# Four layer norms between matrix products: rows centred on two engines, shifts regrouped, weight stripes taken in row groups

### What is the reference?

```python
def layer_norm(x, g, b):
    xf = x.astype(jnp.float32)
    mu = jnp.mean(xf, axis=-1, keepdims=True)
    var = jnp.mean(jnp.square(xf - mu), axis=-1, keepdims=True)
    return ((xf - mu) * lax.rsqrt(var + LN_EPS) * g + b).astype(x.dtype)
...
for layer in range(DEPTH):
    ...
    xp = layer_norm(ALPHA * xp + mix_p, ln_mix_g[layer], ln_mix_b[layer])
    xs = layer_norm(ALPHA * xs + mix_s, ln_mix_g[layer], ln_mix_b[layer])
    ...
    xp = layer_norm(ALPHA * xp + f_p, ln_ffn_g[layer], ln_ffn_b[layer])
    xs = layer_norm(ALPHA * xs + f_s, ln_ffn_g[layer], ln_ffn_b[layer])
```

### What was edited?

VectorE subtracts the mean from rows 3 to 7 of each half itself, between its other steps; GpSimd keeps rows 0 to 2 and does all its sums of the second half before it centres there. The residual shifts of rows 2 to 7 are all issued behind full stripes 1 to 3 (2, 3, 4, then 5, 6, then 7). The low parts of the next product's stripes are made earlier in the norm. In the first token half TensorE takes stripes 0 and 1 with rows 0 to 4, then the sums of the second half, then both stripes with rows 5 to 7, then stripes 2 and 3; the second half goes stripe by stripe as before. GpSimd's 2 MB load of `w1` waits until eight stripes of in1 are done.

```diff
+def centred_at(r, h, m):
+    return (6 * r + 3 * h + m if m < 3 else 10 * r + 5 * h + m - 3) + 1
...
+            po.wait_ge(pieces, PB["in1"] + 8)
             po.dma_start(w1, A["w1"]).then_inc(w1_in, 16)
...
             def halves_first(name, r, rhs):
...
+                    if h == 0:
+                        for s in range(2):
+                            pe.wait_ge(w_lo, PB[name] + (s + 1))
+                            for k in range(5):
+                                pe.wait_ge(ln_x, rows_at(r, 0, k))
+                                part(s, 0, k)
+                        norm_sums(r, 1)
+                        for k in range(5, KC):
+                            pe.wait_ge(ln_x, rows_at(r, 0, k))
+                            for s in range(2):
+                                part(s, 0, k)
+                    for s in range(0 if h else 2, 4):
...
-                out_high(0, 0)
+                out_high(0, 0, 1)
                 if full == 4:
                     square(5, 1)
-                out_high(0, 1)
                 next_high(0)
                 out_high(0, 2, 3)
+                next_high(1)
                 if full == 4:
                     square(6, 1)
-                out_high(0, 4, 5)
+                out_high(0, 4)
                 square(7, 1)
-                next_high(1)
-                out_high(0, 6)
+                out_high(0, 5, 6, 7)
                 next_high(2)
-                out_high(0, 7)
+                next_high(3)
                 moments(1)
                 deviation(1)
-                next_high(3)
                 out_high(1, *range(KC))
...
+                def center(h, m):
+                    ve.wait_ge(ln_delta, 2 * r + h + 1)
+                    ve.tensor_tensor(y[:, m, TOK[h]], y[:, m, TOK[h]], ln_row(r, 0)[:, TOK[h]], ALU.subtract).then_inc(ln_cen, 1)
...
-                        shifted(2)
-                        shifted(3)
-                    if m >= 2:
-                        shifted(m + 2)
+                    if 1 <= m < 4:
+                        for k in ((2, 3, 4), (5, 6), (7,))[m - 1]:
+                            shifted(k)
                 if full == 4:
                     lo(*next_piece(name, 4))
                     add(4, 0)
-                    shifted(6)
                     lo(*next_piece(name, 5))
                     add(5, 0)
-                    shifted(7)
...
                 inverse(0)
                 scaled(0, 0)
+                center(0, 3)
+                scaled(0, 1)
+                out_low(0, 0)
                 if full == 4:
                     add(5, 1)
-                scaled(0, 1)
-                out_low(0, 0)
+                center(0, 4)
                 scaled(0, 2)
                 out_low(0, 1)
+                center(0, 5)
                 next_low(0)
                 scaled(0, 3)
                 out_low(0, 2)
+                next_low(1)
                 if full == 4:
                     add(6, 1)
+                center(0, 6)
                 scaled(0, 4)
                 out_low(0, 3)
+                add(7, 1)
+                center(0, 7)
                 scaled(0, 5)
                 out_low(0, 4)
-                add(7, 1)
...
-                next_low(1)
+                next_low(2)
+                next_low(3)
                 variance(1)
-                next_low(2)
                 inverse(1)
-                for m in range(KC + 1):
+                scaled(1, 0)
+                for m in range(1, KC + 1):
+                    if m + 2 < KC:
+                        center(1, m + 2)
                     if m < KC:
                         scaled(1, m)
-                    if m:
-                        out_low(1, m - 1)
-                    if m == 2:
-                        next_low(3)
+                    out_low(1, m - 1)
...
-                if full == 4:
-                    center(0, 0, 1, 2)
-                    add_rows(1, 4)
-                    center(0, 3, 4, 5)
-                    add_rows(1, 5)
-                    center(0, 6, 7)
-                    add_rows(1, 6)
...
-                center(1, *range(KC))
+                center(0, 0, 1, 2)
+                for m in range(full, KC - 1):
+                    add_rows(1, m)
+                center(1, 0, 1, 2)
```

More of the change, by code:

```diff
@@ L305, in build @@
         hist_in = sem("hist_in")
-        ln_sum, ln_mean, ln_sq, ln_var, ln_std, ln_rs, ln_nrm, ln_x = (
-            sem(n) for n in ("ln_sum", "ln_mean", "ln_sq", "ln_var", "ln_std", "ln_rs", "ln_nrm", "ln_x"))
+        ln_sum, ln_mean, ln_cen, ln_sq, ln_var, ln_std, ln_rs, ln_nrm, ln_x = (
+            sem(n) for n in ("ln_sum", "ln_mean", "ln_cen", "ln_sq", "ln_var", "ln_std", "ln_rs", "ln_nrm", "ln_x"))
         ln_first, ln_shift_sum, ln_shift, ln_z01, ln_w = (
@@ L1444, in halves_first, with part @@
             def halves_first(name, r, rhs):
-                for h in range(2):
-                    pe.wait_ge(half_added, halves_added(r, h, FULL[r] if h == 0 else KC - 1))
-                    for s in range(4):
+                def part(s, h, k):
+                    for w_part, v_part in ((0, 0), (0, 1), (1, 0)):
+                        mm = pe.matmul(ps[:, 2 * s + h, 0:HT], split[s][w_part][:, k * 128:(k + 1) * 128], rhs(k)[v_part][:, TOK[h]],
+                                       start=k == 0 and w_part + v_part == 0, stop=k == KC - 1 and w_part == 1)
+                    return mm
@@ new lines, in halves_first @@
+                for h in range(2):
+                    if h:
+                        pe.wait_ge(half_added, halves_added(r, 1, KC - 1))
+                    else:
+                        pe.wait_ge(half_added, halves_added(r, 1, 5) if FULL[r] == 4 else halves_added(r, 0, KC - 1))
+                        for s in range(2):
+                            pe.wait_ge(freed[s], SB[name])
+                    if h == 0:
[7 more added lines that the diff above has]
+                            pe.wait_ge(ln_x, rows_at(r, 0, k))
+                            for s in range(2):
+                                part(s, 0, k)
+                    for s in range(0 if h else 2, 4):
@@ L1449, in halves_first @@
                         if h == 0:
                             pe.wait_ge(w_lo, PB[name] + (s + 1))
[L1451 to L1456, removed]
@@ L1457, in halves_first @@
-                        mm = half_stripe(2 * s + h, s, KC, rhs, h, True, True, ready, between)
+                        for k in range(KC):
+                            if h and s == 0:
+                                pe.wait_ge(ln_x, rows_at(r, 1, k))
+                            mm = part(s, h, k)
                         if h:
@@ L2176, in scaled @@
                 def scaled(h, m):
-                    ve.wait_ge(ln_cen_pool, rows_at(r, h, m))
+                    ve.wait_ge(ln_cen_pool if m < 3 else ln_cen, centred_at(r, h, m))
                     ve.scalar_tensor_tensor(out=y[:, m, TOK[h]], in0=y[:, m, TOK[h]], scalar=K["ln_g"][:, 8 * r + m:8 * r + m + 1],
                                             in1=ln_row(r, 1)[:, TOK[h]], op0=ALU.mult, op1=ALU.mult).then_inc(ln_nrm, 1)
+                def center(h, m):
+                    ve.wait_ge(ln_delta, 2 * r + h + 1)
+                    ve.tensor_tensor(y[:, m, TOK[h]], y[:, m, TOK[h]], ln_row(r, 0)[:, TOK[h]], ALU.subtract).then_inc(ln_cen, 1)
                 def out_low(h, m):
```

### Where does the old version spend its time?

The page is one execution under the profiler, slowest core; times in us unless marked ns, Lnnn a source line. Parts: engine busy times, 40 slices in busy tenths (PEclk is TensorE's granted clock), DMA queues, the critical chain, the costliest instruction groups (busy, mean ns, idle before and its releaser), DMA issues.

```text
span 1870.6 us, 34969 instructions
## 1 busy us (share of the span) xinstructions
PE 1768.9 (95%) x13058; PEld 1589.3 (85%) x13058; DVE 1022.8 (55%) x1536; ACT 694.5 (37%) x1271; POOL 402.6 (22%) x644
## 2 busy tenths in 40 slices
PE   8999998999999998998888899898979999999997
PEld 8999888999999998997555667575669899999997
DVE  3366577544443546325888664655646754454445
ACT  3222124333332223232777644443443433333213
POOL 0006235000000223002000444444516200000114
PEclk9999789999999999998999999998999999999999
DMA  6221121222222223224000287867742222222222
GB/s 260 90 68 57 35 109 60 102 90 85 83 90 88 89 66 135 90 76 134 1 1 1 92 294 234 281 202 258 255 137 89 74 82 86 90 90 88 86 85 77
DMA packets 90930, 206.24 MB, mean 110 GB/s; under 512 B 13354, under 2 KB 52811, under 8 KB 90067
## 3 DMA queue, kind: packets, MB, share of 16 engines
q1 hardware_dynamic: 73026, 145.00, 23.7%
q0 software_dynamic: 16800, 54.76, 8.6%
q10 hardware_dynamic: 1008, 5.16, 0.7%
HBM read 188.10 MB, written 16.76 MB: 110 GB/s over the span
## 4 chain that ended last, share of the span: by engine, by line
PE 81%; DVE 11%; issue 3%; ACT 2%; DMA 2%; POOL 0%; SPq 0%; DVEq 0%; ACTq 0%; POOLq 0%
PE ps L1424 54%; PE ps L1439 5%; PE ps L764 3%; PE ps L765 3%; PE ps L767 2%; PE ps L876 2%; PE ps L768 2%; PE ps L696 2%; PE ps L710 1%; DVE rest L1133 1%; DVE piece_parts L1954 1%; DVE slots L2179 1%; DMA slots<-in_slc_v 1%; PE ps L686 1%; DVE x_parts L2187 1%
## 5 line engine op out<-in xcount | busy, mean ns | idle before, releaser
L1424 PE MATMUL ps<-x_parts,piece_parts 128*128 128x272 f32 x5952 | 759.5, 290 | 8.4 <-DVE x_parts L1968 7.9
L1424 PEld LDWEIGHTS ps<-x_parts,piece_parts 128*128 128x128 f32 x5952 | 754.3, 190 | 11.6 <-DVE piece_parts L1954 7.9
L1954 DVE TENSOR_TENSOR piece_parts<-ring,piece_parts 128x1024 fp32r<-128x1024 f32 (+1 forms) x200 | 256.1, 1286 | 242.1 <-ACT piece_parts L1722 237.7
L1722 ACT ACTIVATE piece_parts<-ring 128x1024 fp32r<-128x1024 f32 (+1 forms) x200 | 205.7, 1032 | 159.0 <-DMA ring<-in_w_down 99.1
L1424 PE MATMUL ps<-big_parts,piece_parts 128*128 128x272 f32 x1568 | 251.6, 293 | 6.4 <-DVE big_parts L1288 6.4
L1424 PEld LDWEIGHTS ps<-big_parts,piece_parts 128*128 128x128 f32 x1568 | 220.0, 192 | 8.5 <-issue 8.1
L986 ACT ACTIVATE chunk_hi<-slots 128x512 fp32r<-128x512 f32 x128 | 78.8, 628 | 155.3 <-PE ps L767 155.3
L1172 DVE TENSOR_TENSOR slots_low<-slots,chunk_hi 128x512 fp32r<-128x512 f32 x128 | 86.3, 690 | 69.3 <-ACT chunk_hi L986 68.9
L1424 PE MATMUL ps<-hidden_parts,piece_parts 128*128 128x272 f32 x592 | 122.1, 288 | 0.0
L764 PE MATMUL ps<-chunk_hi,x_parts 128*128 128x512 f32 x256 | 104.1, 407 | 2.9 <-ACT chunk_hi L986 2.8
L2429 POOL COPY slots<-slots 128x2 f32 (+1 forms) x44 | 9.3, 212 | 447.2 <-ACT slots L1913 446.9
(11 more groups left out here) (324 smaller groups left out, 2347.2 us busy)
## 6 DMA issues: line engine op xcount, KB each, us to landing
ring<-in_w_up SPq DMA_DIRECT2D x88, 512.0 KB, 3.5
ring<-in_w_in SPq DMA_DIRECT2D x48, 512.0 KB, 3.5
ring<-in_w_down SPq DMA_DIRECT2D x32, 512.0 KB, 3.5
slots<-in_cmp_k SPq DMA_DIRECT2D x128, 128.0 KB, 4.5
slots<-in_cmp_v POOLq DMA_DIRECT2D x128, 128.0 KB, 2.5
slots<-in_slc_k SPq DMA_DIRECT2D x128, 128.0 KB, 3.2
slots<-in_slc_v POOLq DMA_DIRECT2D x96, 128.0 KB, 4.4
ring<-in_w_out SPq DMA_DIRECT2D x16, 512.0 KB, 3.5
```

The lines of the kernel that those rows point to most:

```text
L1424: mm = pe.matmul(ps[:, 2 * psum_set + h, 0:HT], split[slot][w_part][:, k * 128:(k + 1) * 128], rhs(k)[v_part][:, TOK[h]], start=start and ...
L1722: act.activation(split[s][0][:, 0:size], raw[s][:, 0:size], ACT.Copy).then_inc(w_hi, 1)
L1954: ve.tensor_tensor(split[s][1][:, 0:size], raw[s][:, 0:size], as_f32(split[s][0][:, 0:size]), ALU.subtract).then_inc(w_lo, 1)
```

### How fast was the old version?

| what | value |
|---|---|
| median of three runs | 1873.73 us (1870.28 to 1876.12) |
| the profiled execution's own time | 1872.11 us |
| its span | 1870.6 us |
| TensorE matmul busy | 1768.9 us, 95% |
| VectorE busy | 1022.8 us, 55% |
| ScalarE busy | 694.5 us, 37% |
| GpSimd busy | 402.6 us, 22% |
| mean granted clock of TensorE | 0.973 |

### Faster or slower?

New time over old: 1.0051, so slower.

The changed kernel takes 1881.05 us (median of seven runs, 1879.20 to 1886.61) against 1872.69 us for the kernel before (seven runs): a ratio of 1.0051, 95% interval 1.0035 to 1.0067. It is slower by 8.4 us. Its profiled execution took 1879.20 us with a span of 1877.6 us, 7.0 us longer than before.

The account below looks back on a forecast made before the run. At the norms the next product was taken to wait for VectorE, not TensorE. Norms 0 to 2 gain 7 us, out0 loses 1.5 and norm 3 0.5, in sum 5 us: 1868.5 us, range 1861 to 1876 us.

Parts of the forecast that it names:

- The end of the norm moves from 333.35 to some 331 us: 2.3 us gained: Norm 0: stripe 3's 24 matmuls fill TensorE's waiting time, so the norm ends 2.3 us sooner.
- only three half stripes are left behind the last row: End of norm 0: behind VectorE's last row TensorE has 72 matmuls at 0.139 us left, about 10 us.
- The gain at the norms, 2.3 us each: Norms 0, 1 and 2: 2.3 us gained in norm 0, about the same in the others, in sum 7 us.
- VectorE's last row at about the same time: Norms: five added centrings a half cost some 2 us, but most of the slowing overlap with GpSimd's centring goes.
- the rival that was named as the strongest way to a slower kernel: Norms: VectorE's 40 added centrings end each second half 3 us later, about 1880 us; slower by over 0.3% had chance 0.13.
- The shifts in out0, 1.5 us: In out0 shifts of about 2.5 us stand ahead of low parts TensorE already waited 0.96 us for; 1.5 us charged.
- Norm 3, 0.5 us: Norm 3, no product following: the later add of row 7 and rows behind it delay the second half's moments, some 0.5 us.
- The delayed load of `w1`, taken as free: GpSimd's delayed load of w1 was taken to cost nothing.

### Why was the prediction wrong?

The prediction was 1868.5 us, 5 us faster, with a range of 1861 to 1876 us; the kernel came out at 1881.05 us, 8.4 us slower (ratio 1.0051, 1.0035 to 1.0067).

The main cause: a 176 KB load of the convolution's history, which GpSimd issues when the norm's last row is out, now meets the load of the fifth weight stripe into the ring of four slots, takes 4.6 us instead of 2.6, and makes TensorE wait 2.94 us at the start of up0 and 2.86 us at the start of up1, the up-projections of the two feed-forward blocks; behind the waits TensorE ran at a lower granted clock, and the loops of up0 and up1 took 2.41 and 1.52 us longer. Together that is 9.7 us, of which the changed norms gave some back. With nothing but that load moved to an earlier place, the changed kernel took 1870.60 us (0.9984 of before); with nothing but that load made late, the kernel before took 1880.95 us (1.0049).

- *The step that failed*: "The end of the norm moves from 333.35 to some 331 us: 2.3 us gained". The sum ended where TensorE finishes its own half stripes (four stripes by two token halves stand behind each norm). It took for granted that the next stripe would be ready then, and only the changed part's own waits were priced. In the kernel before, the chain from the last row by the history load, the first convolution and its GELU to the fifth stripe's low part took 10.45 us against 11.87 us of TensorE's work, 1.42 us to spare. The forecast that only three half stripes are left behind the last row was right (9.71 us measured, about 10 said), and it was this that spent the margin: the cover shrank by 2.16 us. It also brought the freeing of the ring's first slot next to the last row, so that the two loads met, which added 2.05 us to the chain. With the ring's load held until the history had landed, the waits fell to 0.90 and 0.88 us and the kernel took 1872.96 us.
- *The gain at the norms, 2.3 us each*: the mechanism, that the last stripe of the first token half then fills a wait, was right; the size was read from norm 0 alone, and the clock in it was not seen. From the norm's sums to the end of TensorE's half stripes norm 0 gained 1.57 us; 0.6 us of what is missing is that VectorE's last row came that much later. Norm 2 gained 0.39 us. In the kernel before, the low part that TensorE waited for was as late in both norms, but in norm 0 a granted clock of 0.79 fell behind the wait and made the 120 matmuls there 1.33 us longer, and in norm 2 it fell ahead of the wait and cost nothing. So most of norm 0's gain is the slow matmuls that are gone, and it differs between executions: with the history loaded early, the kernel before had the long wait (2.60 us) and the slow matmuls (16.82 us) in norm 2 too. Norm 1 gained 2.22 us; it has no convolution behind it, so its gain stayed.
- *VectorE's last row at about the same time*: nearly right; from the sums of norm 0 it came 0.6 us later. With nothing but the centring put back on GpSimd, TensorE started its last 78 matmuls at the same time within 0.3 us and the kernel still took 1877.67 us. So the rival that was named as the strongest way to a slower kernel, that VectorE's added centrings end each second half 3 us later, is not what happened; that its time, 1880 us, was close is luck.
- *The shifts in out0, 1.5 us*, because they stand ahead of low parts that TensorE waits for: right, 1.87 us measured. With the shifts put back alone, that stretch took 28.64 us as before and the kernel 1876.51 us.
- *Norm 3, 0.5 us*: right, 0.39 us. *The delayed load of `w1`, taken as free*: it brought something. In the kernel before, that 2 MB load met the ring's load of in1's fifth stripe, which took 6.8 us, and TensorE waited 0.44 us; in the changed kernel that ring load took 3.5 us and the wait is gone. It may be worth more: before, in1's fifth stripe was ready 12.38 us behind the last row of norm 1, and in the changed kernel TensorE has only 9.71 us of work there, so an estimate from these two is a wait of 2.7 us, had `w1` not been delayed. No run tried that alone.

With the history left aside, the change is worth nothing that can be measured: with the load early in both, the changed kernel took 1870.60 us and the kernel before 1870.18 us, where 5 us had been forecast. The stretches of the two first traces would leave it 1.9 us (1.57, 2.22 and 0.39 gained, 1.87 and 0.39 lost); the intervals, 0.12 to 0.15% (2.2 to 2.8 us) to either side, are wider than that.

### What carries over to other kernels?

When a change shortens the work behind which something else is prepared, ask of the trace before how much that preparation had to spare: here 1.42 us, and the change took 2.16. An engine that runs its instructions in order passes a late small load on to whatever stands behind it, so follow the chain past the edited function to the first wait of the next stage. And look at what a slot that is freed sooner will start: here a transfer that met a smaller one on which more depended, and issuing the small one earlier cost nothing. Before a gain is read off one place of a trace, look at the granted clock there: most of what norm 0 gained was a lower clock behind the wait that is gone (1.33 of 1.57 us), and in norm 2 of the same trace that clock fell where it cost nothing.

### What did the runs show of the hardware that was not expected?

- A load of 176 KB issued by GpSimd landed in 2.6 us when it was 2.38 us ahead of a 512 KB ring load issued by SyncE, and in 4.6 us when it was 0.22 us ahead of one. The ring load took longer too, 4.5 us against 3.6, and both landed at about the same time: being issued first did not spare the small one. The Trainium skill, "DMA: Bandwidth & Descriptors", section "Issuing engines are not separate DMA queues", says that transfers started by different engines run on the same 16 DMA engines and interleave; the trace agrees, with 2.0 us more for the smaller load and 0.9 us more for the larger.
- TensorE's granted clock was 1.00 in the 2.94 us in which it stood and 0.83 on average over the first ten microseconds after it went on; the price of the wait, some 2 us more, appears in the next stretch, where nothing waits. Shorter waits did not always bring this: 2.44 us in one run was followed by 0.83, 2.33 us in another by 1.00.
- VectorE's scalings and low parts of 272 columns, with two inputs in SBUF, took 0.49 to 0.50 us with GpSimd quiet and about 1.0 us beside its sums and centrings; an add of the same width with one input in PSUM (`ps`) took 0.44 us beside a centring. The Trainium skill, "GPSIMD Engine Reference", section "Specifications", names SBUF interfaces that GpSimd shares with VectorE, with contention for instructions of two SBUF inputs; the trace agrees, by a factor of about two. This is why the choice of the centring engine made so little difference: five operations of 0.43 us a half were added to VectorE, and in the second half of norm 0 four of its others became 0.5 us shorter.
